# Stick-breaking scores kept in SBUF, V as the weight in two attentions, and probabilities scaled before their transposes

**Profile.** One profiled execution on the slowest core, in us unless ns is written; L12 is line 12 of the kernel. 1 busy time (PEld: TensorE's weight loads), 2 busy tenths in 40 slices (PEclk: granted clock), 3 DMA queues, 4 the chain that ended last, 5 costly groups with the idle time before them and its releaser, 6 DMA issues.

```text
span 2375.1 us, 33371 instructions
## 1 busy us (share of the span) xinstructions
PE 2337.1 (98%) x11172; PEld 1882.4 (79%) x11172; DVE 1307.1 (55%) x1803; ACT 885.8 (37%) x1380; POOL 256.0 (11%) x211
## 2 busy tenths in 40 slices
PE   8999999999999999999999999999999999999998
PEld 6777678888888887767878888887887787888886
DVE  5344756643434779965465444574444646544455
ACT  6465545442333522233332222254444333222222
POOL 2021100201010400004040000040000303000003
PEclk9999999999999999999999999999999999999999
DMA  4211223333334423412123333332111312333332
GB/s 140 62 57 50 63 74 95 115 89 98 97 97 126 119 74 115 115 36 88 54 71 98 94 94 104 88 99 63 54 55 43 89 54 71 98 96 94 102 89 88
DMA packets 395190, 202.44 MB, mean 85 GB/s; under 512 B 13553, under 2 KB 392961, under 8 KB 395105
## 3 DMA queue, kind: packets, MB, share of 16 engines
q1 hardware_dynamic: 394160, 198.82, 28.7%
q0 software_dynamic: 944, 2.49, 0.3%
HBM read 199.16 MB, written 2.10 MB: 85 GB/s over the span
## 4 chain that ended last, share of the span: by engine, by line
PE 86%; issue 6%; DVE 2%; POOL 1%; ACT 1%; DVEq 1%; POOLq 1%; DMA 1%; SPq 0%; ACTq 0%
PE bank L1698 23%; PE bank L1700 23%; PE bank L1699 23%; PE bank L2087 2%; PE bank L2079 2%; PE bank L1679 2%; PE bank L2107 2%; PE bank L2297 1%; PE bank L2186 1%; PE bank L2162 1%; PE bank L2269 1%; DVE m_w_lo L1064 1%; POOL m_sumsq L492 1%; POOLq L491 1%; PE bank L2272 1%
## 5 line engine op out<-in xcount | busy, mean ns | idle before, releaser
L569 ACT ACTIVATE m_w_hi<-m_raw 128x1024 fp32r<-128x1024 f32 x340 | 360.3, 1060 | 941.9 <-PE bank L1700 901.5
L1698 PE MATMUL bank<-m_h_hi,m_w_hi 128*128 128x512 f32 x1504 | 611.8, 407 | 1.5 <-DVE m_w_lo L1136 0.9
L1700 PE MATMUL bank<-m_h_hi,m_w_lo 128*128 128x512 f32 x1504 | 587.1, 390 | 0.0
L1699 PE MATMUL bank<-m_h_lo,m_w_hi 128*128 128x512 f32 x1504 | 586.0, 390 | 0.0
L1064 DVE TENSOR_TENSOR m_w_lo<-m_raw,m_w_hi 128x1024 fp32r<-128x1024 f32 x340 | 458.2, 1348 | 93.8 <-ACT m_w_hi L569 89.0
L1698 PEld LDWEIGHTS bank<-m_h_hi,m_w_hi 128*128 128x128 f32 x1504 | 282.8, 188 | 65.6 <-issue 6.4
L1700 PEld LDWEIGHTS bank<-m_h_hi,m_w_lo 128*128 128x128 f32 x1504 | 282.3, 188 | 60.6
L1699 PEld LDWEIGHTS bank<-m_h_lo,m_w_hi 128*128 128x128 f32 x1504 | 282.9, 188 | 57.7 <-issue 4.3
L1698 PE MATMUL bank<-m_f_hi,m_w_hi 128*128 128x512 f32 x688 | 268.7, 391 | 0.2 <-DVE m_w_lo L1064 0.2
L1700 PE MATMUL bank<-m_f_hi,m_w_lo 128*128 128x512 f32 x688 | 267.8, 389 | 0.0
L1699 PE MATMUL bank<-m_f_lo,m_w_hi 128*128 128x512 f32 x688 | 267.7, 389 | 0.0
(11 more groups left out here) (361 smaller groups left out, 3118.5 us busy)
## 6 DMA issues: line engine op xcount, KB each, us to landing
m_raw<-in_ff_w SPq DMA_DIRECT2D x256, 256.0 KB, 3.1
m_raw<-in_conv_pw_w SPq DMA_DIRECT2D x48, 256.0 KB, 4.2
m_raw<-in_w_in SPq DMA_DIRECT2D x47, 256.0 KB, 3.1
m_raw<-in_w_ffn_gate SPq DMA_DIRECT2D x44, 256.0 KB, 3.1
m_raw<-in_w_ffn_up SPq DMA_DIRECT2D x44, 256.0 KB, 3.2
m_raw<-in_w_ffn_down SPq DMA_DIRECT2D x40, 256.0 KB, 3.0
m_raw<-in_w_gate SPq DMA_DIRECT2D x32, 256.0 KB, 3.0
m_mem_w<-in_mem_wk SPq DMA_DIRECT2D x32, 256.0 KB, 3.1
```

Of the source, the lines that this page charges most:

```text
L569: act.activation(WH[:, v % 2], RAW[:, v % 2], ACT.Copy).then_inc(s.w_hi, 1)
L1698: pe.matmul(o, WH[:, r, k, :], hi, start=start, stop=False)
L1699: pe.matmul(o, WH[:, r, k, :], lo, start=False, stop=False)
L1700: last = pe.matmul(o, WL[:, r, k, :], hi, start=False, stop=stop)
```

**Timings so far.**

| | before |
|---|---|
| median of 3 runs | 2377.47 us (2376.75 to 2379.87) |
| profiled execution, its time | 2377.37 us |
| its span | 2375.1 us |
| TensorE matmul busy | 2337.1 us |
| VectorE busy | 1307.1 us |
| ScalarE busy | 885.8 us |
| granted TensorE clock, mean | 0.995 of full |

**Reference program.**

```python
# stick-breaking (8 heads of 64), key s before query t
z = einsum('bhqd,bhkd->bhqk', qb, kf) * scale
log_1mb = where(mask, log_sigmoid(-z), 0.0)
between = cumsum(log_1mb, axis=3, reverse=True) - log_1mb
a = where(mask, exp(log_sigmoid(z) + between), 0.0)
out = einsum('bhqk,bhkd->bhqd', a, vf)

# forgetting attention (16 heads of 64), causal
s = einsum("bqhd,bkhd->bhqk", qi, k) * scale
s = s + (ci[..., :, None] - c_bhs[:, :, None, :])
p = softmax(where(mask, s, -inf))
out = einsum("bhqk,bkhd->bqhd", p, v) @ w_o

# memory attention (4 heads of 256, 256 memory rows), in two layers
p = softmax(einsum("bshd,bmhd->bhsm", q, k) / sqrt(256))
out = einsum("bhsm,bmhd->bshd", p, v) @ w_o
```

**Change tried.**

- Stick-breaking: ScalarE copies the scores from PSUM to a tile in SBUF; the second score products are left out, the sums start in the bank, and VectorE adds bank and tile ahead of the exponential.
- Forgetting and memory attention: VectorE scales the exponentials by the reciprocal of their sum, in place, before they are transposed. V is then the weight and the transposed probabilities are the moving operand, so that the product comes out transposed; the scaling of the product and the transposes of the output go.
- Forgetting attention: transposes of eight blocks are joined to six groups, products with V from eight groups to two, scores from four hooks to two. The scaling of the last block stands behind the unit's eviction and ahead of the low part of a weight.
- The hook of the norm's matmul in three first units changes, and some pieces move between steps.

```diff
+        ZS = [at(f"sb_scores{e}", kb, [P, 10 * P]) for e, kb in enumerate((128, 133))]
-        FPT = at("fox_pt", 194, [P, 2, T])
+        FPT = [at(f"fox_pt{i}", kb, [P, 2 * T]) for i, kb in enumerate((194, 182))]
+        FOX_TURNS = ((0, 1), (2, 3), (4,), (5,), (6,), (7,))
+        FOX_PT_AT = ((0, 0), (0, P), (0, 2 * P), (0, 4 * P), (1, 0), (1, 3 * P), (0, 0), (0, T))
...
+                def kept():
+                    for g in (2, 0, 1):
+                        for e in range(2):
+                            act.activation(sb_part(ZS[e], g), sb_bank(e, g), ACT.Copy).then_inc(s.sb_kept, 1)
+
                 def exps():
-                    for e, g, n in BANK_ORDER:
-                        act.wait_ge(s.sb_c, p * 8 + n)
-                        act.activation(sb_part(AT[e], g), sb_bank(e, g), ACT.Exp).then_inc(s.sb_x, 1)
+                    for i, (e, g, _) in enumerate(BANK_ORDER):
+                        act.wait_ge(s.sb_sum, p * 6 + (i + 1))
+                        act.activation(sb_part(AT[e], g), sb_part(AT[e], g), ACT.Exp).then_inc(s.sb_x, 1)
...
-                    return [fox_high(prev) + [ex(0), turned_v(FV, s.fx_vt, s.fx_v, p), ex(1), pt(0), ex(2), pt(1), ex(3)],
-                            [pt(2), ex(4), pt(3), ex(5), pt(4), ex(6), pt(5)],
-                            ([fox_split(p + 1)] if more else []) + [ex(7), pt(6), pt(7)]]
+                    return [fox_high(prev) + [ex(0), ex(1), turned_v(FV, s.fx_vt, s.fx_v, p), pt(0), ex(2), ex(3), pt(1)],
+                            [ex(4), ex(5), pt(2), ex(6), pt(3), ex(7)],
+                            [pt(4)] + ([fox_split(p + 1)] if more else []) + [pt(5)]]
...
+                def exponents():
+                    for e, g, n in BANK_ORDER:
+                        dve.wait_ge(s.sb_c, p * 8 + n)
+                        dve.tensor_tensor(sb_part(AT[e], g), sb_bank(e, g), sb_part(ZS[e], g), ALU.add)\
+                            .then_inc(s.sb_sum, 1)
...
-                def on():
...
-                    for b in range(QB):
-                        bank = OB if b < 2 else SBK[2]
-                        last = dve.tensor_scalar(MON[:, b, :], bank[:, (b % 2) * MEM:(b % 2 + 1) * MEM],
-                                                 ST[:, 12 + b:13 + b], None, ALU.mult)
-                    last.then_inc(s.me_on, 1)
+                def nr(b):
+                    dve.wait_ge(s.me_exp, y + b + 1)
+                    dve.reciprocal(ST[:, 12 + b:13 + b], ST[:, 8 + b:9 + b])
+                    dve.drain()
+                    dve.tensor_scalar(MP[:, b % 2, :], MP[:, b % 2, :], ST[:, 12 + b:13 + b], None, ALU.mult)\
+                        .then_inc(s.me_p, 1)
...
-                    return [fox_low(prev) + [mx(0), mx(1), mx(2), mx(3)],
-                            [mx(4), mx(5), mx(6), mx(7)],
-                            ([fox_current(p + 1)] if more else []) + [on]]
+                    return [fox_low(prev) + [mx(0), mx(1), nr(0), nr(1), mx(2), mx(3), nr(2), nr(3)],
+                            [mx(4), mx(5), nr(4), nr(5), mx(6), mx(7), nr(6)],
+                            [fox_current(p + 1)] if more else []], ((), [nr(7)], ())
...
-                        if i == 3:
-                            pe.wait_ge(s.sb_c, p * 8 + 4)
-                        scores(Z_ORDER[i], False)
+                        pe.wait_ge(s.sb_kept, p * 6 + (2 if i == 0 else 6))
...
-                    first_unit(HH, HL)
+                    first_unit(HH, HL, hook=3)
...
-                        o = (OB if b < 2 else SBK[2])[:, (b % 2) * MEM:(b % 2 + 1) * MEM]
-                        for j in range(MB):
-                            last = pe.matmul(o, MPT[:, b % 2, j * P:(j + 1) * P],
-                                             MV[layer][:, j, n * MEM:(n + 1) * MEM], start=(j == 0), stop=(j == MB - 1))
+                        for t, bank in enumerate((OB, SBK[2])):
+                            c = n * MEM + t * P
+                            for j in range(MB):
+                                last = pe.matmul(bank[:, b * P:(b + 1) * P], MV[layer][:, j, c:c + P],
+                                                 MPT[:, b % 2, j * P:(j + 1) * P], start=(j == 0), stop=(j == MB - 1))
...
-                def ot():
-                    pe.wait_ge(s.me_on, 4 * layer + n + 1)
-                    for t, bank in enumerate((TR, SBK[3])):
-                        for b in range(QB):
-                            last = turn(bank[:, b * P:(b + 1) * P], MON[:, b, t * P:(t + 1) * P])
-                        last.then_inc(s.me_ot, 1)
...
-                return {f + 1: [sc(0), sc(1)], f + 2: [tr(0), sc(2)], f + 3: [av(0), tr(1), sc(3)],
-                        f + 4: [av(1), tr(2)], f + 5: [av(2), tr(3)], f + 6: [av(3)], f + 8: [ot]}
+                return {f + 1: [sc(0), sc(1)], f + 2: [sc(2)], f + 2.5: [tr(0)], f + 3: [sc(3)],
+                        f + 3.5: [av(0), tr(1)], f + 4.5: [av(1), tr(2)], f + 5.5: [av(2), tr(3)], f + 6.5: [av(3)]}
...
-                first_unit(HH, HL)
+                first_unit(HH, HL, hook=(2.5, 2)[layer])
...
-                    def av(x):
+                    def av(half):
                         def f():
...
-                            for j in range(b + 1):
-                                last = pe.matmul(OB[:, b * P + 64 * e:b * P + 64 * e + 64],
-                                                 FPT[:, x % 2, j * P:(j + 1) * P], FV[:, j, 64 * e:64 * e + 64],
-                                                 start=(j == 0), stop=(j == b))
+                            for b in (2 * half, 2 * half + 1):
+                                for j in range(b + 1):
+                                    for e in range(2):
+                                        r = 64 * e
+                                        last = pe.matmul(OB[r:r + 64, b * P:(b + 1) * P], FV[:, j, r:r + 64],
+                                                         fox_pt(2 * b + e, j), start=(j == 0), stop=(j == b))
...
-                    if prev is not None:
-                        at(-0.5, turned_o(FON, s.fx_on, prev + 1, s.fx_ot))
...
+                    return {-0.5: [sc(0), sc(1)], 1: [vt], 2: [tr(0)], 3.5: [tr(1), sc(2), sc(3)], 6.5: [av(0), tr(2)],
+                            7.5: [tr(3)], 8.5: [tr(4)], 9.5: [tr(5)], 10.5: [av(1)]}
```

More of the change, by code:

```diff
@@ L25 @@
 PAD = TAPS - 1
-FOX_STEP, FOX_TR, FOX_AV = 1.0, 1.5, 3.0
 PE_TAPS_LAST = 14
@@ L282, in build, with fox_pt @@
         FP = at("fox_p", 190, [P, 2, T])
-        FPT = at("fox_pt", 194, [P, 2, T])
+        FPT = [at(f"fox_pt{i}", kb, [P, 2 * T]) for i, kb in enumerate((194, 182))]
+        FOX_TURNS = ((0, 1), (2, 3), (4,), (5,), (6,), (7,))
+        FOX_PT_AT = ((0, 0), (0, P), (0, 2 * P), (0, 4 * P), (1, 0), (1, 3 * P), (0, 0), (0, T))
+        def fox_pt(x, j=0, n=1):
+            i, c = FOX_PT_AT[x]
+            return FPT[i][:, c + j * P:c + (j + n) * P]
         LF = at("log_f", 190, [P, 4, T])
@@ L941, in memory_attention @@
                     a = memory_pieces(layer, n)
-                    step(None, late + a[0:4])
-                    step(None, a[4:8])
+                    step(None, late + a[0:6])
+                    step(None, a[6:8])
                     late = a[8:]
@@ L1003, in oh @@
                     def oh():
-                        act.wait_ge(s.fx_ot, p + 1)
-                        act.activation(pick(FOH, p), TR[:], ACT.Copy).then_inc(s.fx_oh, 1)
+                        act.wait_ge(s.fx_av, p * 2 + 2)
+                        act.activation(pick(FOH, p), OB[:], ACT.Copy).then_inc(s.fx_oh, 1)
                     return [] if p is None else [oh]
@@ L1025, in ex, with pt @@
                         return f
-                    def pt(x):
+                    def pt(g):
                         def f():
-                            w = (x // 2 + 1) * P
-                            act.wait_ge(s.fx_tr, p * 8 + (x + 1))
-                            act.activation(FPT[:, x % 2, 0:w], TR[:, 0:w], ACT.Copy).then_inc(s.fx_pt, 1)
-                        return f
-                    return [fox_high(prev) + [ex(0), turned_v(FV, s.fx_vt, s.fx_v, p), ex(1), pt(0), ex(2), pt(1), ex(3)],
-                            [pt(2), ex(4), pt(3), ex(5), pt(4), ex(6), pt(5)],
-                            ([fox_split(p + 1)] if more else []) + [ex(7), pt(6), pt(7)]]
+                            n = sum(x // 2 + 1 for x in FOX_TURNS[g])
+                            act.wait_ge(s.fx_tr, p * 6 + (g + 1))
+                            act.activation(fox_pt(FOX_TURNS[g][0], 0, n), TR[:, 0:n * P], ACT.Copy).then_inc(s.fx_pt, 1)
+                        return f
+                    return [fox_high(prev) + [ex(0), ex(1), turned_v(FV, s.fx_vt, s.fx_v, p), pt(0), ex(2), ex(3), pt(1)],
+                            [ex(4), ex(5), pt(2), ex(6), pt(3), ex(7)],
+                            [pt(4)] + ([fox_split(p + 1)] if more else []) + [pt(5)]]
                 group([None] * 3, [[], [], [fox_split(0)]])
@@ L1197, in low @@
```

(125 more changed lines are left out.)

12 lines of the change are left out of this document (4 added, 8 removed).

**Effect.** New time over old: 0.9843, so faster.

The changed kernel takes 2340.53 us (median of 4 runs, 2338.66 to 2340.75) against 2377.18 us before (median of 4 runs, 2376.75 to 2379.87): a ratio of 0.9843, 95% interval 0.9832 to 0.9855, 36.7 us less.

What follows compares the result with a forecast made beforehand. The prediction took TensorE, busy 98% of the span, to set the end nearly everywhere. Savings of 10.5 + 15 + 7.6, about 33 to 35 us, off 2377.18 us gave 2343 us, between 2329 and 2357.

Steps and rivals of the forecast that it cites:

- Stick-breaking, 10.5 us: Stick-breaking: dropping the second score products saves their own time, about 2.6 us a pair of heads, 10.5 us for four pairs.
- Forgetting attention, 15 us net: Forgetting attention: 2.3 us a pair, 18 us for eight pairs, less 3 us taken back for waits.
- V as the weight: Forgetting attention's value product: overlapping passes of two heads and fewer, larger groups save 1.4 us a pair.
- The output's transposes: Forgetting attention: dropping the transposes of the output saves 0.5 us a pair.
- joined scores and transposes: Forgetting attention: joining score groups and transpose groups saves 0.4 us a pair.
- Waits behind the scaling: 3 us forecast: Forgetting attention: scaling now stands between exponential and transpose, so 3 us of the gain is taken back for waits.
- the strong rival: Forgetting attention: six transpose groups a pair each wait about 1 us, 48 us in all, about 2392 us; slower: chance 0.04.
- Memory attention, 7.6 us from transposes: Memory attention: eight output transposes dropped per head save about 0.95 us net, 7.6 us for eight heads.
- waits and tails: Memory attention: waits in the two tails cost some 1 us, which the shorter end there about returns.

**Why the prediction was right, and where its terms were off.**

The prediction was 2343 us with a range of 2329 to 2357; the measured 2340.53 us lies inside. The main cause of the gain is the one it named: TensorE is busy 98% of the span, and the change takes work from it. TensorE's busy time fell by 37.8 us (39.1 us in the page, 1.3 us of it missing records) and the span by 38.7 us. Runs show the two large parts: with the dropped score products computed again, and nothing else changed, the kernel took 2355.38 us, 14.9 us of the gain; with the two heads of the V product issued one after the other instead of in turn it took 2349.16 us, 8.6 us of it.

- *Stick-breaking, 10.5 us: mis-sized.* The second score products were priced by their own time, about 2.6 us for a pair of heads. Leaving them out gave 3.49 us a pair and 14 us in all, because each of the four places also lost two slow steps, about 0.1 us into the 64-row products and 0.1 us out of them. That the replacement on ScalarE and VectorE costs nothing held: with the products computed again, 13.8 of the stage's 14.1 us came back.
- *Forgetting attention, 15 us net: 14.7 us in the two traces, its terms less so.* V as the weight was put at 1.4 us a pair through overlap of the two heads. Measured from the steps at the hooks, eight groups of a pair cost 2 x (0.23 + 0.45 + 0.67 + 0.89) = 4.5 us, and the two that replace them 0.95 + 1.87 = 2.8 us: 1.65 us, of which 1.42 us vanished when the heads no longer alternated. The output's transposes gave about 0.45 us a pair (the hook with the first scores took 1.45 us with them and 1.01 us without them); this is read from the timelines, no run isolates it. But a pair became only 1.84 us shorter, so 0.25 us went elsewhere. Nearly all of it is the wait for the scaling in the next point; the 0.4 us a pair expected of joined scores and transposes, 3.2 us in all, did not come. There are fewer entries, but the joined groups have slow steps inside: four transposes directly ahead of 64-row scores take 0.58 us to the next start, ahead of a dense matmul 0.35 us, and two score groups in a row have a step of 0.21 us between them, where 0.11 us led on to the transposes before. About 1.5 us of the 14.7 us are clock: at the end of this stage the old trace ran longer at half clock than the new one, and whether the change brought that about is not shown (last section).
- *Waits behind the scaling: 3 us forecast.* The profile names 1.4 us in the last pair; with 0.14 us in the first pair and 0.23 us in each of the six others, read from the steps, they come to about 3 us. That the strong rival, 1 us at every group of transposes, did not occur is a matter of about 1 us: with the last scaling moved behind a weight's low part on VectorE, the kernel took 2348.34 us, as each of seven pairs waited 1.15 us or more.
- *Memory attention, 7.6 us from transposes: near (8.0 us), by a different split.* Eight transposes added again at the old places cost 0.89 us per head in the first three heads of a layer and 0.43 us in the fourth, instead of 0.95 us, and brought the kernel to 2347.29 us; in the stages they are 6.0 us. The remaining 2 us are waits and tails, which the prediction let cancel; no run isolates them.
- *Not forecast:* 1.25 us between the branches' product and the convolution's second one. In the old kernel the norm's matmul stood at a hook where it waited 0.90 us for GpSimd's sum of squares; with its hook moved from 2 to 3 the sum is there and TensorE does not wait.

The range, 14 us to either side, was wide against these misses, none of which is over 4 us. That the forecast came within 3 us owes something to luck: 3.5 us too little in stick-breaking stand against 3.2 us too much for the joined groups.

**What to carry to other kernels.**

Where one engine is busy nearly all the time, price a removed piece by the step from the instruction ahead of it to the one behind it, entry and exit included, not by its own duration: here that was 3.5 us instead of 2.6 us. A product with 64 output features was worth turning round here so that the 64 are the weight's columns, since two such products could be issued in turn; the order of the loop alone was worth 8.6 us. Before an idle time in a trace is called a wait, compare the counts of matmuls and weight loads: 1.3 us of "issue" were eight missing records. When work moves to a second engine, look up how long before its use its result is ready, since the queue's order decides that: 1.1 us of slack held here, and one operation of 1.23 us put ahead of the scaling spent it and cost 7.8 us.

**What the hardware showed unexpectedly.**

TensorE's granted clock fell to half for some microseconds behind some short idle gaps and not behind others of the same length. At the end of the first memory attention, TensorE before the change (timeline, the first matmul behind the gap; then stretches of 2 us: busy times by engine, granted clock, DMA):

```profile
1204.79 0.49 PE L1698 MATMUL bank<-m_o_hi,m_w_hi 128*128 128x512 f32 x1 [1.87 <-DVE m_w_lo L1064]
```

```profile
1206.00:1208.00 2.00, 2.00 (x10) 1.62 (x10) 1.88 (x2) 0.72 (x1) 1.87 (x1) 1.00 0.88 259
```

And after it:

```profile
1185.27 0.49 PE L1710 MATMUL bank<-m_o_hi,m_w_hi 128*128 128x512 f32 x1 [1.87 <-DVE m_w_lo L1075]
```

```profile
1187.00:1189.00 2.00, 2.00 (x6) 1.53 (x5) 2.00 (x2) 0.40 (x1) 1.86 (x2) 0.50 0.75 223
```

The wait is 1.87 us in both, but only after the change does the clock drop to 0.50, 1.2 GHz of 2.4, once the matmuls have resumed; eight 512-column steps then take 0.43 instead of 0.23 us, which costs 1.6 us. At the end of the second memory attention it is the other way round: a granted clock of 0.56 at 1976 us before the change, 1.00 at the same place after it. So the stage table's 2.7 and 5.25 us for two layers of equal work are, with 1.6 us put right in each, about 4.3 and 3.65 us.

A longer such stretch stands at the end of the forgetting attention, where both traces drop, before the change and after it:

```profile
1846.00:1848.00 2.00, 2.00 (x6) 1.57 (x5) 1.79 (x3) 0.72 (x1) 1.23 (x1) 0.50 0.73 208
```

```profile
1814.00:1816.00 2.00, 2.00 (x6) 1.56 (x6) 1.79 (x3) 0.72 (x1) 1.32 (x1) 0.54 0.70 211
```

Before, the clock is down from 1840 to 1850 us, and some fifteen 512-column steps take about 0.2 us longer each, about 3 us; after, it is down from 1814 to 1818 us, 1.6 us. So about 1.5 us of the 14.7 us gained in this stage are clock. Whether the change shortened that stretch, by taking out the wait for the scaled output (1.0 us) ahead of it, no run shows. In the trace with one head after the other none of the three places has a drop. Such stretches differ from trace to trace and account for differences of 1 to 3 us; theories that differ by less have to be told apart at the stage, not by the total.
